# A hybrid attention and convolution layer on eight cores: the depthwise convolution as 16-channel by 8-shift matmuls that give two time steps a column

## The chip, the cores and the metric

One Trainium2 chip, 8 NeuronCores. Every core works on its own 2048 of the 16384 time steps (plus a halo of 128 in front of them); the cores exchange nothing. The metric is the device time of the slowest core in microseconds (us). About 0.3% (3 us) is what a measurement of this kernel can tell from no change.

## The reference, cut to what matters

```python
h = rms_norm(x, pre_norm_g)
p = h @ w_in + b_in                      # 2048 -> 5376 columns
q, k, v, g_attn, glu_val, glu_gate, g_conv = split(p)
attn = sliding_window_attention(partial_rope(q), partial_rope(k), v, sinks) * silu(g_attn)
# conformer_conv, 1024 channels:
c = glu_val * sigmoid(glu_gate)
c = depthwise_causal_conv(c, w_dw) + b_dw          # 31 taps along time, each channel by itself
c = silu(layer_norm(c, ln_g, ln_b))                # over the 1024 channels
conv = (c @ w_pw + b_pw) * silu(g_conv)
x = x + rms_norm(concat([attn, conv]) @ w_out + b_out, post_norm_g)
```

## The kernel before

Each core goes through its 2048 time steps in two superblocks (s = 0 and 1) of 1024. A superblock has these stages, in this order: norm and transposes, q/k/v projections, the attention gate (L899), **the GLU stage** (loop at L1123), the conv gate with the layer norm beside it (gconv, L1157; ln_chunk, L1207), the pointwise matmuls (L1245) and the output projection (L1276).

In the GLU stage the loop runs over eight groups of 128 channels, c = 0 to 7. One pass of it does for group c the GLU matmuls in three pieces of the time axis (glu_group: value L944, gate L954; ScalarE evicts them at L947 and L957, VectorE multiplies them at L962), stores the 1056 products of every channel to a scratch in DRAM (conv_store) and loads them back in a shuffled form (conv_shuffle), and does the convolution of the group before, c - 1 (conv_taps, L992). In that form the 128 partitions hold 32 channels by 4 shifts in time, so that one matmul with a weight block of 128 x 32 adds 4 taps for 32 channels, and four such matmuls stand beside each other in the array. Eight steps of 4 taps make 32 taps, for each half of 512 time steps: 64 matmuls for each group (L998). The weight blocks are diagonal pieces that VectorE builds (make_diag, L979). ScalarE evicts a half with the bias (L1005) and squares it (L1014); GpSimd adds both to the running sums for the layer norm (L1015, L1017).

Attention is woven into the same loop. `tick()` (L1112) is called four times in a pass; on even ticks it issues, for units of 128 queries by 8 heads, in this order: the product of probabilities and values of a unit three back (att_o, L1094, VectorE L1099), the normalization of the last unit (att_n: VectorE L1068 and L1070, GpSimd L1071), and the scores of a new unit (att_s: TensorE L1030; VectorE copy L1036, maximum L1044, small operations L1047 and L1050). On odd ticks it masks transposed probabilities (att_t, VectorE L1082, twice). The eight exponentials of a unit and that of the sink (att_e, ScalarE L1057, L1063) are issued within the next glu_group, four behind the value eviction L947 and four behind the gate eviction L957. So a pass has two units: **unit A**, scored behind the second glu_group, whose exponentials stand in the third; and **unit B**, scored behind the convolution, whose exponentials stand in the first glu_group of the next pass. There is one set of four PSUM banks for scores, so the next scores wait for the exponentials of the last unit. Every engine works through its own queue in the order in which the program issues; nothing reorders it.

```python
for c in range(8):
    glu_group(c, 0); tick()          # exponentials of unit B; masks
    glu_group(c, 1); tick()          # scores of unit A
    glu_group(c, 2); glu_fin(c); conv_store(c); tick()   # exponentials of unit A; masks
    make_diag(c)
    if c > 0: conv_taps(c - 1, 0); conv_taps(c - 1, 1)
    conv_shuffle(c); tick()          # scores of unit B
```

Behind the loop come gconv(0), gconv(1), the convolution of the last group and gconv(2), then the statistics (L1190 to L1204) and, beside gconv(3) to gconv(7), ln_chunk for the eight channel groups: for each of two halves of 512 time steps a subtraction (L1211) and a multiplication (L1214) on VectorE and a Silu on ScalarE (L1217). The first group of pointwise matmuls (L1245) contracts over all eight of them.

## Time and profile before

| what | us |
|---|---|
| median of 3 runs (lowest, highest) | 1062.01 (1059.55, 1062.65) |
| profiled execution, span of the slowest core (2); the page gives no other time of its own for it | 1058.9 |
| spans of the eight cores | 1049.1 to 1058.9 |
| busy: TensorE, VectorE, ScalarE, GpSimd | 1007.3, 545.9, 402.8, 215.1 |
| GLU stage, superblock 0 and 1 (from its first scores to gconv) | 168 to 342, 683 to 849 |
| conv gate and layer norm | 342 to 405, 849 to 912 |

Times of the trace count from the start of the span. A busy TensorE counts the time in which at least one matmul is under way, so it does not tell whether the engine could have gone faster.

### The profile page before, as it was taken

How to read it: one execution, taken by the hardware profiler on the slowest of the kernel's cores; microseconds unless marked ns; L12 is line 12 of the kernel's file. 1: busy time of each engine (PE TensorE's matmuls, PEld its weight loads, DVE VectorE, ACT ScalarE, POOL GpSimd, SP SyncE). 2: the span in 40 equal slices, each digit the busy share in tenths (PEclk: the TensorE clock that was granted, in tenths of full speed). 3: DMA queues.
4: the chain of work that ended last, by engine and by line, in shares of the span. 5: the costliest groups of instructions: out<-in, count | busy, mean ns of one | idle time of the engine just before them, and what ended most of it. 6: DMA issues, size and time to landing. Idle time of an engine off the chain costs nothing.

```text
span 1058.9 us, 17240 instructions; the slowest of 8 cores (1049.1 to 1058.9 us)
## 1 busy us (share of the span) xinstructions
PE 1007.3 (95%) x6625; PEld 534.6 (50%) x6682; DVE 545.9 (52%) x921; ACT 402.8 (38%) x999; POOL 215.1 (20%) x216
## 2 busy tenths in 40 slices
PE   4899999898999999999999999989999899999996
PEld 2785445454555444445544644455566544444443
DVE  5475203576767294267545640146777638433334
ACT  4441123564565362045321221255665545302112
POOL 1180000244444400000000000013454450000000
PEclk9999999998999999999999999999999999999999
DMA  8968544598898889978597423376788976983435
GB/s 220 229 151 143 100 80 85 127 192 161 172 211 175 178 185 169 235 176 200 102 145 155 80 41 69 71 171 151 172 195 181 214 171 144 185 163 63 77 71 109
DMA packets 68402, 156.69 MB, mean 148 GB/s; under 512 B 45681, under 2 KB 46065, under 8 KB 57969
## 3 DMA queue, kind: packets, MB, share of 16 engines
q0 software_dynamic: 8928, 80.74, 43.6%
q1 hardware_dynamic: 59394, 74.85, 27.4%
q8 instruction: 54, 0.88, 0.3%
q14 instruction: 26, 0.21, 0.1%
HBM read 188.99 MB, written 36.83 MB: 213 GB/s over the span
## 4 chain that ended last, share of the span: by engine, by line
PE 68%; DVE 13%; ACT 7%; DMA 6%; issue 3%; POOL 2%; SPq 0%; ACTq 0%; DVEq 0%
PE psum L1276 19%; PE psum L899 10%; PE psum L1157 10%; PE psum L1245 5%; PE psum L668 5%; ACT arena L1057 5%; DMA arena<-arena 4%; PE psum L944 3%; PE psum L954 3%; DMA arena<-x_ext 2%; DVE arena L1044 2%; DVE psum L1036 2%; PE psum L664 2%; PE psum L651 2%; DVE arena L1082 2%
## 5 line engine op out<-in xcount | busy, mean ns | idle before, releaser
L1276 PE MATMUL psum<-arena 128*128 128x512 bf16 x939 | 207.2, 379 | 1.1
L1276 PEld LDWEIGHTS psum<-arena 128*128 128x128 bf16 x960 | 93.6, 98 | 111.4
L944 PE MATMUL psum<-arena 128*128 128x352 bf16 (+1 forms) x768 | 125.6, 318 | 0.0
L954 PE MATMUL psum<-arena 128*128 128x352 bf16 (+1 forms) x768 | 120.7, 310 | 0.0
L1057 ACT ACTIVATE arena<-psum,arena 128x128 f32<-128x128 f32 x256 | 94.0, 367 | 55.4 <-DVE arena L1047 37.3
L1157 PE MATMUL psum<-arena 128*128 128x512 bf16 x498 | 110.1, 379 | 1.2 <-issue 0.5
L899 PE MATMUL psum<-arena 128*128 128x512 bf16 x502 | 110.5, 379 | 0.5
L944 PEld LDWEIGHTS psum<-arena 128*128 128x128 bf16 x768 | 74.2, 100 | 44.6 <-issue 7.1
L1036 DVE COPY_PREDICATED psum<-arena,psum 128x1024 f32<-128x1024 uint16 x32 | 38.7, 1210 | 109.6 <-PE psum L1030 109.6
L954 PEld LDWEIGHTS psum<-arena 128*128 128x128 bf16 x768 | 75.1, 98 | 37.7
L1294 ACT ACTIVATE arena<-arena 128x2048 bf16<-128x2048 f32 x15 | 28.6, 1909 | 152.2 <-DVE arena L1279 152.2
L1071 POOL TENSOR_TENSOR arena<-arena 128x1024 bf16<-128x1024 f32 x32 | 60.5, 1890 | 119.4 <-DVE arena L1070 119.4
L1157 PEld LDWEIGHTS psum<-arena 128*128 128x128 bf16 x512 | 49.8, 98 | 61.4 <-issue 2.4
L1279 DVE TENSOR_TENSOR arena<-psum,arena 128x512 f32<-128x512 f32 x60 | 41.3, 689 | 76.2 <-PE psum L1276 66.8
L899 PEld LDWEIGHTS psum<-arena 128*128 128x128 bf16 x512 | 50.0, 98 | 59.9
L962 DVE SCALAR_TENSOR_TENSOR arena<-arena 128x352 bf16<-128x352 f32 (+1 forms) x48 | 24.9, 520 | 101.0 <-ACT arena L957 101.0
L152 POOL DMA_DIRECT2D arena<-w_in x33 | 18.6, 570 | 230.0 <-PE psum L899 108.8
L998 PE MATMUL psum<-arena 128*32 128x512 bf16 x1024 | 58.4, 379 | 0.0
L668 PE MATMUL psum<-arena 128*128 128x512 bf16 x249 | 56.2, 379 | 1.4 <-ACT arena L828 0.8
L1245 PE MATMUL psum<-arena 128*128 128x512 bf16 x252 | 55.4, 379 | 0.2
L947 ACT ACTIVATE arena<-psum,arena 128x352 f32<-128x352 f32 (+1 forms) x48 | 26.1, 545 | 76.5 <-PE psum L944 74.3
L527 ACT ACTIVATE arena<-arena 128x2048 bf16<-128x2048 f32 x17 | 32.5, 1912 | 57.8 <-DMA arena<-x_ext 57.8
(143 smaller groups left out, 1265.8 us busy)
## 6 DMA issues: line engine op xcount, KB each, us to landing
arena<-w_in POOLq DMA_DIRECT2D x12, 2048.0 KB, 15.8
arena<-x_ext SPq DMA_DIRECT2D x18, 1024.0 KB, 12.2
arena<-w_in POOLq DMA_DIRECT2D x15, 1024.0 KB, 10.3
out<-arena POOLq DMA_DIRECT2D x15, 1024.0 KB, 8.2
arena<-w_out POOLq DMA_DIRECT2D x6, 2048.0 KB, 19.7
scr<-arena SPq DMA_DIRECT2D x16, 264.0 KB, 3.0
arena<-scr SPq DMA_DIRECT2D x16, 264.0 KB, 4.1
arena<-scr SPq DMA_DIRECT2D x16, 263.8 KB, 5.6
```

What stands on the lines that cost most here:

```text
L668: cx.op('pe', lambda e, k=k: e.matmul(out=bank[b], lhsT=xv[:, k, c0:c0 + 128], rhs=wq.ap[:, k, :], start=(k == 0), stop=(k == 15)), R=[wq, ...
L899: cx.op('pe', lambda e, k=k, b=b, c0=c0, c=c: e.matmul(out=bank[b], lhsT=wga[c // 4].ap[:, k, (c % 4) * 128:(c % 4 + 1) * 128], rhs=xv[:, ...
L944: cx.op('pe', lambda e, k=k: e.matmul(out=bank[bv][:, 0:n], lhsT=wbuf.ap[:, k, o:o + 128], rhs=xv[:, k, st:st + n], start=(k == 0), stop=( ...
L954: cx.op('pe', lambda e, k=k: e.matmul(out=bank[bg][:, 0:n], lhsT=wbuf.ap[:, k, o + 128:o + 256], rhs=xv[:, k, st:st + n], start=(k == 0), ...
L998: cx.op('pe', lambda e, m=m, g=g, o=o: e.matmul(out=bank[by][32 * g:32 * (g + 1), :], lhsT=dg.ap[:, m, g, :], rhs=rs.ap[:, g, o:o + 512], ...
L1036: cx.op('dve', lambda e: e.copy_predicated(out=SV[:, :, 0, :], mask=msel_u.unsqueeze(1).broadcast_to([128, 8, 128]), data=SV[:, :, 1, :]), ...
L1057: cx.op('act', lambda e, h=h: e.activation(out=eu.ap[:, h, :], in_=SV[:, h, 0, :], func=AF.Exp, scale=0.125, bias=st["nm"].ap[:, h:h + 1], ...
L1071: cx.op('pool', lambda e: e.tensor_tensor(out=pu.ap, in0=eu.ap, in1=st["rden"].ap.unsqueeze(2).broadcast_to([128, 8, 128]), op=ALU.mult), ...
L1157: cx.op('pe', lambda e, k=k, b=b, c0=c0: e.matmul(out=bank[b], lhsT=wgc[c // 4].ap[:, k, (c % 4) * 128:(c % 4 + 1) * 128], rhs=xv[:, k, c0 ...
L1245: cx.op('pe', lambda e, k=k, b=b, t2=t2, c2=c2: e.matmul(out=bank[b], lhsT=wpw[c2 // 4].ap[:, k, (c2 % 4) * 128:(c2 % 4 + 1) * 128], rhs=z ...
L1276: cx.op('pe', lambda e, k=k: e.matmul(out=bank[b], lhsT=MIX.ap[:, k, j * 128:(j + 1) * 128], rhs=wo[n][k][0].ap[:, wo[n][k][1], :], start= ...
L1279: cx.op('dve', lambda e: e.tensor_tensor(out=y.ap[:, n * 512:(n + 1) * 512], in0=bank[b], in1=bout.ap[:, n * 512:(n + 1) * 512], op=ALU.ad ...
```

## The change

The partitions of the shuffled form now hold 16 channels by 8 shifts in time. A weight block is still 128 x 32, but its 32 columns are 16 channels by two phases: the same eight shifts, with the taps moved by one step, give the output at two neighbouring time steps. Four steps instead of eight cover the 32 taps, and a matmul of 512 columns covers 1024 time steps: 32 matmuls for each channel group instead of 64 (conv_mm, two sets of 16, h = 0 and 1).

- The GLU product is written in two planes, even and odd time steps; the store, the tail and the shuffle follow (eight loads of 16 partitions in place of four of 32).
- A column set h holds, of every 32 partitions, 16 with the channels of one phase and 16 with the other. For each of the two outputs (even steps p = 0, odd steps p = 1) ScalarE evicts set 0 with a scale that is 1 on the partitions that belong there and 0 elsewhere, and VectorE adds set 1, multiplied by the complement (L1027). In p = 1 the channels lie swapped by 16 partitions within each 32; constants are given swapped (C_BDW1 and others), and behind the layer norm a STREAM_SHUFFLE on VectorE swaps them back, in ln_chunk.
- make_diag goes to GpSimd. Squares and sums become conv_sums, issued one pass later, behind glu_group(c, 0).
- The pointwise eviction writes every second time step. The masks for attention come by a DMA that casts, in place of a VectorE copy.

```diff
@@ glu_group
                 cx.op('dve', lambda e: e.scalar_tensor_tensor(
-                    out=hg.ap[:, h0:h0 + n], in0=u.ap[:, 0:n], scalar=1.0, in1=v.ap[:, 0:n], op0=ALU.add, op1=ALU.mult),
+                    out=hg.ap[:, :, h0 // 2:(h0 + n) // 2], in0=u.ap[:, 0:n].rearrange("p (t b) -> p b t", b=2),
+                    scalar=1.0, in1=v.ap[:, 0:n].rearrange("p (t b) -> p b t", b=2), op0=ALU.add, op1=ALU.mult),
                     R=[u, v], W=[hg])
...
             def make_diag(c):
                 dg = diag[c % 2]
-                cx.op('dve', lambda e: e.tensor_tensor(
...
+                cx.op('pool', lambda e: e.tensor_tensor(
+                    out=dg.ap.rearrange("p g m (k c) -> p (g m k) c", c=16),
+                    in0=cp[:, C_EYE:C_EYE + 16].unsqueeze(1).broadcast_to([128, 64, 16]),
+                    in1=cp[:, C_WDW + c * 64:C_WDW + (c + 1) * 64].unsqueeze(2).broadcast_to([128, 64, 16]),
+                    op=ALU.mult), R=[cpb_], W=[dg])
...
             def conv_shuffle(c):
-                for i in range(4):
...
+                for i in range(8):
+                    cx.dma('sp', rs.ap[16 * i:16 * (i + 1), :, 0:NSH - 3],
+                           scr[c % 2].rearrange("(g p) b n -> p g b n", p=16)[:, :, i % 2, i // 2:i // 2 + NSH - 3],
+                           s_rs, R=[scr_t[c % 2]], W=[rs], group=True)
...
+            def conv_mm(c, h):
                 dg = diag[c % 2]
                 by = nbank()
...
+                for m in range(4):
+                    for q in range(4):
+                        cx.op('pe', lambda e, m=m, q=q: e.matmul(
+                            out=bank[by][32 * q:32 * (q + 1), :], lhsT=dg.ap[:, 2 * q + h, m, :],
+                            rhs=rs.ap[:, 2 * q + h, 1 + 4 * m:513 + 4 * m], start=(m == 0), stop=(m == 3),
+                            tile_position=(0, 32 * q)), R=[dg, rs], W=[BK[by]])
+                return by
...
+            def conv_taps(c):
+                bx = conv_mm(c, 0)
+                for p in range(2):
+                    ysl = yT[c][p]
+                    cb = (C_BDW, C_BDW1)[p]
+                    cx.op('act', lambda e, ysl=ysl, p=p, cb=cb: e.activation(
+                        out=ysl.ap, in_=bank[bx], func=AF.Identity, scale=half(p, 0), bias=cp[:, cb + c:cb + c + 1]),
+                        R=[BK[bx], cpa], W=[ysl])
+                bz = conv_mm(c, 1)
+                for p in range(2):
+                    ysl = yT[c][p]
+                    cx.op('dve', lambda e, ysl=ysl, p=p: e.scalar_tensor_tensor(
+                        out=ysl.ap, in0=bank[bz], scalar=half(p, 1), in1=ysl.ap, op0=ALU.mult, op1=ALU.add),
+                        R=[BK[bz], cpa, ysl], W=[ysl])
+
+            def conv_sums(c):
+                for p in range(2):
...
+                        cx.op('act', lambda e, sb_=sb_, ysl=ysl: e.activation(out=sb_.ap, in_=ysl.ap, func=AF.Square),
+                              R=[ysl], W=[sb_])
+                        cx.op('pool', lambda e, yss=yss, ysl=ysl: e.tensor_tensor(out=yss.ap, in0=yss.ap, in1=ysl.ap, op=ALU.add),
+                              R=[ysl, yss], W=[yss])
+                        cx.op('pool', lambda e, qss=qss, sb_=sb_: e.tensor_tensor(out=qss.ap, in0=qss.ap, in1=sb_.ap, op=ALU.add),
+                              R=[sb_, qss], W=[qss])
...
             for c in range(8):
                 glu_group(c, 0)
+                if c > 1:
+                    conv_sums(c - 2)
                 tick()
                 glu_group(c, 1)
...
                 make_diag(c)
                 if c > 0:
-                    conv_taps(c - 1, 0)
-                    conv_taps(c - 1, 1)
+                    conv_taps(c - 1)
                 conv_shuffle(c)
...
             gconv(0)
+            conv_sums(6)
             tick()
             wgc[1] = wload(w_in, 4864, R=[rs])
             gconv(1)
             tick()
-            conv_taps(7, 0)
-            conv_taps(7, 1)
+            conv_taps(7)
+            conv_sums(7)
             tick()
...
@@ ln_chunk
+                    if t2:
+                        cx.op('dve', lambda e, zsl=zsl: e.stream_shuffle(
+                            out=zsl.bitcast(F32), in_=zsl.bitcast(F32), mask=SWAP), R=[zT[c]], W=[zT[c]])
...
-                    msl = mixc[8 + c2].ap[:, t2 * 512:(t2 + 1) * 512]
+                    msl = mixc[8 + c2].ap.rearrange("p (u b) -> p b u", b=2)[:, t2, :]
```

Three places where the order of instructions moves follow; the bracket names the semaphores that a row waits for (es_ an engine, ds_ a DMA).

VectorE, superblock 1, a pass with c of 2 or more, from the third GLU product to the score copy of unit B (L1027 the blends, L1128 the att_o product, L1097 and L1099 the normalization, L1065 the score copy, by the lines of the changed kernel). Before:

```order
L962 SCALAR_TENSOR_TENSOR arena<-arena 128x320 [waits es_act]
L1082 TENSOR_TENSOR arena<-arena 128x1024 [waits ds_pt1]
L1082 TENSOR_TENSOR arena<-arena 128x1024 [waits es_dve]
L979 TENSOR_TENSOR arena<-arena 128x1024
L1099 TENSOR_TENSOR arena<-psum,arena 128x4x128 [waits es_pe]
L1068 TENSOR_TENSOR arena<-arena 128x8 [waits es_act]
L1070 RECIPROCAL arena<-arena 128x8 [waits es_dve]
L1036 COPY_PREDICATED psum<-arena,psum 128x8x128 [waits es_pe]
```

After:

```order
L968 SCALAR_TENSOR_TENSOR arena<-arena 128x2x160 [waits es_act]
L1111 TENSOR_TENSOR arena<-arena 128x1024 [waits ds_pt1]
L1111 TENSOR_TENSOR arena<-arena 128x1024 [waits es_dve]
L1027 SCALAR_TENSOR_TENSOR arena<-psum,arena 128x512 [waits es_pe,es_act]
L1027 SCALAR_TENSOR_TENSOR arena<-psum,arena 128x512 [waits es_act]
L1128 TENSOR_TENSOR arena<-psum,arena 128x4x128 [waits es_pe]
L1097 TENSOR_TENSOR arena<-arena 128x8
L1099 RECIPROCAL arena<-arena 128x8 [waits es_dve]
L1065 COPY_PREDICATED psum<-arena,psum 128x8x128 [waits es_pe]
```

The weight blocks, which waited for nothing, are gone; in their place stand two blends that wait for TensorE and for ScalarE's evictions.

ScalarE, the same pass, from the gate eviction of the first GLU group to the value eviction of the third (L1042 the squares). Before:

```order
L957 ACTIVATE arena<-psum,arena 128x352 [waits es_pe]
L1057 ACTIVATE arena<-psum,arena 128x128 [waits es_act] x4
L1063 ACTIVATE arena<-arena 128x8 [waits es_dve]
L947 ACTIVATE arena<-psum,arena 128x352 [waits es_pe]
L957 ACTIVATE arena<-psum,arena 128x352 [waits es_pe]
L947 ACTIVATE arena<-psum,arena 128x320 [waits es_pe]
```

After:

```order
L963 ACTIVATE arena<-psum,arena 128x352 [waits es_pe]
L1086 ACTIVATE arena<-psum,arena 128x128 [waits es_act] x4
L1092 ACTIVATE arena<-arena 128x8 [waits es_dve]
L1042 ACTIVATE arena<-arena 128x512 x2
L953 ACTIVATE arena<-psum,arena 128x352 [waits es_pe]
L963 ACTIVATE arena<-psum,arena 128x352 [waits es_pe]
L953 ACTIVATE arena<-psum,arena 128x320 [waits es_pe]
```

Two squares now stand between the exponentials of unit B and the evictions of the second GLU group; before, they stood behind the conv evictions.

GpSimd, the same pass, from the tail copy of one pass to that of the next (L986 the weight blocks, L1100 the normalization, L1044 and L1046 the sums). Before:

```order
L975 COPY arena<-arena 128x32 [waits es_dve]
L1015 TENSOR_TENSOR arena<-arena 128x512 [waits es_act]
L1017 TENSOR_TENSOR arena<-arena 128x512 [waits es_act]
L1015 TENSOR_TENSOR arena<-arena 128x512 [waits es_act]
L1017 TENSOR_TENSOR arena<-arena 128x512 [waits es_act]
L1071 TENSOR_TENSOR arena<-arena 128x1024 [waits es_dve]
L152 DMA arena<-w_in 128x4096
L1071 TENSOR_TENSOR arena<-arena 128x1024 [waits es_dve]
```

After:

```order
L982 COPY arena<-arena 128x2x16 [waits es_dve]
L986 TENSOR_TENSOR arena<-arena 128x1024
L1100 TENSOR_TENSOR arena<-arena 128x1024 [waits es_dve]
L1044 TENSOR_TENSOR arena<-arena 128x512 [waits es_pool]
L1046 TENSOR_TENSOR arena<-arena 128x512 [waits es_act]
L1044 TENSOR_TENSOR arena<-arena 128x512
L1046 TENSOR_TENSOR arena<-arena 128x512 [waits es_act]
L152 DMA arena<-w_in 128x4096
L1100 TENSOR_TENSOR arena<-arena 128x1024 [waits es_dve]
```

The four sums and the weight load behind them moved from ahead of unit A's normalization to behind it.

## Rows read from the trace of the kernel before

**Rows 1.** The head of the page and its part 1.

```profile
span 1058.9 us, 17240 instructions; the slowest of 8 cores (1049.1 to 1058.9 us)
...
PE 1007.3 (95%) x6625; PEld 534.6 (50%) x6682; DVE 545.9 (52%) x921; ACT 402.8 (38%) x999; POOL 215.1 (20%) x216
```

**Rows 2.** Timeline of TensorE (start, length, line): convolutions of passes 1 and 7, a wait.

```profile
206.07 3.65 PE L998 MATMUL psum<-arena 128*32 128x512 bf16 x64
...
337.44 3.65 PE L998 MATMUL psum<-arena 128*32 128x512 bf16 x64
...
720.23 3.65 PE L998 MATMUL psum<-arena 128*32 128x512 bf16 x64
...
764.35 0.40 PE L1094 MATMUL psum<-arena 128*32 128x512 bf16 x4 [0.30 <-DVE arena L1082]
...
844.10 3.65 PE L998 MATMUL psum<-arena 128*32 128x512 bf16 x64
```

**Rows 3.** The chain of waits within 743 to 790 us (start, length, what).

```profile
750.08 0.47 ACT arena L1057 x2
...
755.65 0.53 DVE arena L962
...
764.20 1.14 DVE arena L979
765.33 0.60 DVE arena L1099
765.93 0.56 DVE arena L1068
...
769.14 1.03 DVE arena L1047
...
770.32 0.47 ACT arena L1057 x2
```

**Rows 4.** Timeline of ScalarE around two convolutions: evictions and a square.

```profile
744.88 0.63 ACT L1014 ACTIVATE arena<-arena 128x512 f32<-128x512 f32 x1
745.41 0.67 ACT L1005 ACTIVATE arena<-psum,arena 128x512 f32<-128x512 f32 x1
...
764.35 0.68 ACT L1005 ACTIVATE arena<-psum,arena 128x512 f32<-128x512 f32 x1
```

**Rows 5.** Timeline of GpSimd: one of the sums.

```profile
768.88 1.26 POOL L1017 TENSOR_TENSOR arena<-arena 128x512 f32<-128x512 f32 x1
```

**Rows 6.** L1047 by its line: count, shortest/median/longest ns.

```profile
L1047 DVE SCALAR_TENSOR_TENSOR arena<-arena x32: 166/168/1649, 173.4 to 843.5; 128x8 f32<-128x8 f32 x32
```

**Rows 7.** Groups by line and shape: count, busy us, mean ns, idle before.

```profile
L1071 POOL TENSOR_TENSOR arena<-arena 128x1024 bf16<-128x1024 f32 x32 | 60.5, 1890 | 119.4 <-DVE arena L1070 119.4
...
L1250 DVE SCALAR_TENSOR_TENSOR arena<-psum,arena 128x512 bf16<-128x512 f32 x32 | 24.0, 750 | 42.9 <-PE psum L1245 42.9
```

**Rows 8.** Timelines of the layer norm, superblock 0: VectorE (first, last), ScalarE, TensorE.

```profile
379.42 0.63 DVE L1211 TENSOR_TENSOR arena<-arena 128x512 f32<-128x512 f32 x1
...
400.00 0.69 DVE L1214 TENSOR_TENSOR arena<-arena 128x512 f32<-128x512 f32 x1
...
384.90 0.81 ACT L1217 ACTIVATE arena<-arena 128x512 bf16<-128x512 f32 x1 [0.33 <-DVE arena L1214]
...
405.51 6.85 PE L1245 MATMUL psum<-arena 128*128 128x512 bf16 x31
```

**Rows 9.** Timeline of TensorE around its longest wait in the GLU stage.

```profile
253.15 0.62 PE L1094 MATMUL psum<-arena 128*32 128x512 bf16 x4 [2.83 <-DVE arena L1082]
...
256.34 4.31 PE L944 MATMUL psum<-arena 128*128 128x352 bf16 x16
260.49 2.55 PE L954 MATMUL psum<-arena 128*128 128x352 bf16 x16
```

**Rows 10.** Busy us of PE, PEld, DVE, ACT, POOL; then granted clock, DMA share.

```profile
253.00:275.00 22.00, 20.79 (x152) 11.67 (x156) 15.02 (x22) 8.39 (x32) 9.30 (x6) 0.84 0.93 186
```

**Rows 11.** Part 6 of the page: weight halves, count, size, median us to landing.

```profile
arena<-w_in POOLq DMA_DIRECT2D x15, 1024.0 KB, 10.3
```

116 lines of the change are left out of this document (58 added, 58 removed).

## The prediction

> **What bounds the kernel now.** I read the page first: TensorE is busy 95% of the span, VectorE 52% and ScalarE 38% [rows 1], which reads like a kernel bound by matmuls, and the change halves one kind of them. Then I read TensorE's timeline in the GLU stage, where the convolution stands: from one pass to the next it waits only 0.30 us, for VectorE's mask product L1082 [rows 2]. That short wait decides the case, since it says that TensorE, full as it is, is the one that follows. So the third view was the chain of waits over two passes of superblock 1. It never touches TensorE: from the exponentials of unit B (750.08) over the GLU product L962, the scores' copy, maximum and L1047 to the exponentials of unit A, back over VectorE (L1082, L979, L1099, L1068, L1047) to the next exponentials of unit B at 770.32 [rows 3]. That loop, ScalarE and VectorE in turn, takes 20.24 us, and TensorE's own work in a pass is just 0.30 us less. What the change does to this loop decides, not what it does to TensorE.
>
> The length of the stage I take from convolution to convolution: from pass 1 to pass 7 it is 131.37 us in superblock 0 (206.07 to 337.44) and 123.87 us in superblock 1 (720.23 to 844.10) [rows 2], six passes each. Superblock 1 is six loops of 20.24 (121.4) and 2.4 us of waits; superblock 0 has 10 us of waits, the longest before 253.15 [rows 9].
>
> **TensorE's part.** Sixteen convolutions of 3.65 us [rows 2] become half as long: 1.83 us each, 29.2 us over the kernel. In the GLU stage that falls into a wait; only the two behind gconv(1), where TensorE is dense, can give 1.83 us each.
>
> **The loop, link by link.** (a) From unit B's to unit A's exponentials. Two squares now stand on ScalarE ahead of the evictions that L962 waits for. One costs 0.53 us from start to start (744.88 to 745.41) [rows 4], so L962 comes 1.06 us later, as long as ScalarE has no idle time there, and the chain shows none. Then GpSimd. L1047, eight elements with two operands in SBUF, takes 0.17 us as a rule and 1.03 us at 769.14; there it ends at 770.17, within 0.03 us of the end of the sum that began at 768.88 [rows 3, 5, 6]. So such an operation waits until the running GpSimd instruction is over. The sums now run just here: the first follows the first square, and each takes 1.26 us, so by the same clock L962 meets the second (wait 1.1 us), and L1068 the last one (about 0.65 us). L962 never stood beside GpSimd before, so its price is bounded: below 0, above one sum for each of the two, 2.5 us; I take 1.75, since L962 is of L1047's kind (SCALAR_TENSOR_TENSOR with two SBUF operands). Link (a) grows by 2.8 us, bounds 1.06 and 3.6.
>
> The Trainium skill, SBUF — State Buffer, section "SBUF: two separate sides", says that VectorE and GpSimd hold a shared port pair exclusively for a whole instruction, and counts among its users a VectorE operation with two SBUF inputs against a GpSimd operation that reads SBUF. L1047 agrees (1.03 against 0.17 us); by that rule L962 would wait in full, by the rows alone the lower bound is open, and that case is a rival below.
>
> (b) From unit A's to the next unit B's exponentials. L979 leaves VectorE: L1099 started 1.13 us behind it [rows 3]. In its place the first blend waits for ScalarE's eviction, which starts at 764.35, behind the exponentials of unit A, and takes 0.68 us [rows 4]; two blends, priced like L1250 at 0.75 us [rows 7], bring L1099 to 764.35 + 0.68 + 0.07 + 1.4 = 766.4 instead of 765.33. With no sum beside it, L1068 should take 0.16 instead of 0.56 [rows 3]. L1047 then meets unit A's normalization (1.89 us [rows 7]) and the sum behind it and ends 0.3 us later than now. Link (b) grows by 0.3 us; without any such wait it would shrink by 0.2. The weight blocks on GpSimd have 1024 outputs like L1071; at 1.89 us they are over before L1068 comes, and even at 3 us.
>
> The loop becomes 20.24 + 2.8 + 0.3 = 23.3 us. Six passes are 140: **+16** in superblock 1 and **+9** in superblock 0, where the old waits go, because the transposes of probabilities start earlier (GpSimd's sums no longer stand ahead of unit B's normalization). Where the stall goes: TensorE now waits about 5 us ahead of unit B's scores in each pass. After such a wait it came back slow: 16 matmuls took 4.31 us, the next 16 2.55, and the granted clock of that stretch is 0.84 [rows 9, 10], so part of it was at 1.2 GHz in place of 2.4. These 1.76 us lie within the loop's slack in the passes, but not behind the last, where gconv(0) is dense work: **+1.8** for each superblock.
>
> **Layer norm.** VectorE does eight groups from 379.42 to 400.69, 2.66 us each; TensorE comes to L1245 at 405.51 [rows 8], 4.8 us later, so it waits for nothing. Now a STREAM_SHUFFLE stands behind each second Silu, in VectorE's queue, and the next group waits behind it: a handover of 0.15, the Silu's 0.81 [rows 8], another 0.05, and the shuffle. The trace has none; for 256 elements I take the middle, 0.42 us, between 0.17 (eight elements, L1047 [rows 6]) and 0.69 (512 elements, L1214 [rows 8]). A group takes 4.1 us, eight 32.7: the last is ready at 412.1, and with the shorter convolution ahead at 410.3. TensorE would be at L1245 at 403.7, and the eighth matmul of its first group needs the last one: it ends at 410.6 in place of 407.2, **+3.4**, and restarts slow, +1.8 as above: **+5.2** for each superblock (bounds +3 and +7).
>
> The Trainium skill, VectorE: DVE Perf Modes, section "The perf-mode tier table", gives a STREAM_SHUFFLE some 2400 ns for 2048 elements; for 256 an estimate from it is 0.3 us, and the sum would be 2 us less. No row here shows one.
>
> **At no cost:** the eight shuffle loads (four before) have most of a pass until the next convolution; the strided eviction of L1250's successor is hidden under the eight matmuls for each (31 take 6.85 us, so eight 1.8 [rows 8]); the masks' DMA lies among the weight loads of the first stage; the plane-wise GLU product is taken at the old 0.53 us [rows 3]. The halves of the weights of 1 MB are now issued behind the sums, by the clock of link (a) 5 us behind unit B's exponentials; a half that the next pass needs then has some 10 us left, and lands after a median of 10.3 [rows 11]. I take that as just in time; late is a rival.
>
> **Sum:** 16 + 9 + 2 x 1.8 + 2 x 5.2 = 39. The profiled span is 1058.9 us [rows 1], 3.1 below the median of 1062.0; I carry that over: 1098 from the span, 1101 from the median. Since nearly every uncertain term was taken towards its upper bound, I say **1098**.
>
> **Rivals.**
> - *GpSimd does not hold L962 and L1068 up.* The loop is then 20.24 + 1.06 - 0.2 = 21.1: 126.6 for six passes, +3 and -5 us. With 3.6 and 10.4 as above: **1074**. For it: no row shows L962 beside GpSimd. Against it: L1047's 1.03 us. 23%.
> - *TensorE bounds after all, and the change is faster.* If VectorE and ScalarE catch up within the time that the shorter convolution opens, all 29.2 us come off: 1062.0 - 29.2 = **1033**. It decides itself at a loop of 20.24 us: below that, every pass gains. It would need the squares to slip into idle time of ScalarE and the blends not to wait. For it: TensorE's 95%, and its work per pass is within 0.3 us of the loop. Against it: the chain has no TensorE in it. 10%.
> - *The weight halves come too late.* Three halves in each superblock are needed within about 10 us; 3 us of wait for each, nothing hidden, is 18 us on top: **1116**. For it: the median landing of 10.3 us [rows 11] leaves no reserve. Against it: the loop has slack for TensorE in the same place. 10%.
> - *The change doesn't do what it says or cancels:* the 16 matmuls of a set don't stand beside each other and convolution stays at 3.65 us, while the loop and layer norm keep to their lower bounds (-2 for the loop, 3.6 for the restarts, no shuffle stall): about **1064**. 5%.
>
> **How the numbers follow.** The forecast has 52%, with a range of its own of 1086 to 1110 (bounds of links and layer norm). The range of 8 in 10 takes in the lock-free loop and the cancelled case, and the late weights in part: 1064 to 1112. Below lie 10%, above some 6%. What a measurement can tell from no change is 0.3%, 3 us: faster 0.10, same 0.05, slower 0.85.
>
> **What would show it.** Convolutions of about 1.8 us; from pass 1 to pass 7 some 140 us in both superblocks; in each pass a wait of some 5 us of TensorE ahead of unit B's scores, ended by ScalarE's exponentials or VectorE, and a first GLU group of 4.3 us behind it; L962's successor at 1 us and more in the second GLU group; a wait of 4 to 5 us within the first group of pointwise matmuls, ended by the shuffle. I would be wrong if the loop stays at 20 us or below, if the GLU product is never stretched, or if the pointwise matmuls start without a wait.

## The result, and the profile after

The changed kernel takes **1124.06 us** (median), the kernel before 1060.98 in the same rounds: a ratio of 1.0592, 95% interval 1.0572 to 1.0611, 63 us slower. The forecast was 1098, slower, in a range up to 1112. The direction held, the size did not. Medians are of all executions; some of these ran slower, with the cores of a die at a lower granted clock, and the ratios, and the gains and losses named behind them, leave those out.

The head of the page and part 1, against [rows 1]:

```profile
span 1122.7 us, 16404 instructions; the slowest of 8 cores (1113.9 to 1122.7 us)
...
PE 1012.5 (90%) x6170; PEld 528.3 (47%) x6170; DVE 566.9 (50%) x968; ACT 403.9 (36%) x999; POOL 243.2 (22%) x233
```

TensorE shows 455 matmuls fewer (the change takes out 512; the trace lacks some records) and is busy 5 us longer; its mean granted clock is 0.962 in place of 0.990. Where the 63.8 us of the two spans lie, from TensorE's timelines (the start of one kind of matmul to the start of the next; passes 1 to 7 as in [rows 2]):

| stretch | before | after | difference | forecast |
|---|---|---|---|---|
| passes 1 to 7, superblock 0 | 131.4 | 148.0 | +16.6 | +9 |
| passes 1 to 7, superblock 1 | 123.9 | 144.6 | +20.7 | +16 |
| last convolution of the passes to gconv(0), both | 9.6 | 14.0 | +4.4 | 0 |
| gconv and sums up to the pointwise matmuls, both | 126.7 | 127.0 | +0.3 | 0 (3.6 - 3.7) |
| pointwise matmuls, both | 55.3 | 70.3 | +15.1 | +14.1 |
| output projection of superblock 0 | 117.9 | 123.1 | +5.2 | 0 |
| before pass 1 of superblock 0 | 206.1 | 208.0 | +1.9 | 0 |

The forecast's terms stand here where the time would show them. The restarts of 1.8 us behind the last pass and the 3.7 us that the two shorter convolutions behind gconv(1) give back both fall between gconv(0) and the pointwise matmuls. The +3.4 of the layer norm is what was left of a stall of 5.2 us after one of those 1.83 us was taken off; with the restart of 1.8 that is 7.0 for each superblock.

One pass of the GLU stage. First TensorE's timeline (start, length, line, count, wait ahead and what ended it):

```profile
280.50 1.92 PE L1006 MATMUL psum<-arena 128*32 128x512 bf16 x32
285.12 0.40 PE L1123 MATMUL psum<-arena 128*32 128x512 bf16 x4 [2.71 <-DVE arena L1111]
287.62 0.62 PE L1123 MATMUL psum<-arena 128*32 128x512 bf16 x4 [2.10 <-DVE arena L1111]
...
289.14 4.86 PE L950 MATMUL psum<-arena 128*128 128x352 bf16 x16
...
307.05 1.92 PE L1006 MATMUL psum<-arena 128*32 128x512 bf16 x32
```

The convolution is halved, as forecast: 32 matmuls in 1.92 us. But there are two waits now, both for L1111, the product of probabilities and masks (L1082 before), and both ahead of the attention output L1123, not of unit B's scores. Behind them the first 16 matmuls of the next pass, by which the text measures its first GLU group, take 4.86 us in place of 2.55; the granted clock is 0.52 from 289.1 to 294.0 and 1.00 from 295 to 300. The second wait, of 1.9 to 2.1 us, stands in every pass. VectorE and then GpSimd in the same stretch:

```profile
283.59 0.53 DVE L968 SCALAR_TENSOR_TENSOR arena<-arena 128x352 bf16<-128x352 f32 x1 [2.54 <-ACT arena L963]
...
284.30 3.18 DVE L1111 TENSOR_TENSOR arena<-arena 128x1024 bf16<-128x1024 bf16 x2
287.40 1.40 DVE L1027 SCALAR_TENSOR_TENSOR arena<-psum,arena 128x512 f32<-128x512 f32 x2
...
301.84 0.83 DVE L968 SCALAR_TENSOR_TENSOR arena<-arena 128x352 bf16<-128x352 f32 x1 [2.78 <-ACT arena L963]
302.59 0.68 DVE L1128 TENSOR_TENSOR arena<-psum,arena 128x512 bf16<-128x512 f32 x1
303.19 0.63 DVE L1097 TENSOR_TENSOR arena<-arena 128x8 f32<-128x8 f32 x1
```

```profile
285.01 1.92 POOL L986 TENSOR_TENSOR arena<-arena 128x1024 bf16<-128x1024 f32 x1
...
302.25 1.55 POOL L1046 TENSOR_TENSOR arena<-arena 128x512 f32<-128x512 f32 x1
```

The two mask products take 3.18 us together; the pair at 297.65, with GpSimd idle, takes 1.41. The weight block L986 begins on GpSimd at 285.01, when the first is done, and ends at 286.93; the second, 2.46 us long, ends half a microsecond behind it. So the price that the forecast had put at nothing stands here: 2.46 in place of 0.69, 1.77 us, on the path to TensorE.

The chain of waits of this kernel (800 to 851 us; start, length, what) shows the loop that this path belongs to, against [rows 3]:

```profile
803.88 2.47 DVE arena L1111
...
806.49 0.62 PE psum L1123 x3
807.11 0.97 PE psum L1059 x8
808.08 4.77 PE psum L950 x16
...
820.69 1.11 DVE arena L968
821.80 0.60 DVE arena L1128
822.40 0.56 DVE arena L1097
...
829.62 2.47 DVE arena L1111
```

It goes from the held-up mask product over the attention output, unit B's scores and TensorE's first two GLU groups to the second GLU product, unit A's scores and exponentials, the third product and the mask products again: 25.7 us here, 24.5 the next time. TensorE, which the chain before never touched, now has half of it. The hold-ups of L968 and L1097 by the sums lie on it too, the squares do not.

What TensorE waited for (us in all, times, longest), against 10.6 us for L1082 before:

```profile
PE psum L1123 <- DVE arena L1111: 57.6, 28, 2.7
PE psum L1281 <- DVE arena L1255: 11.3, 4, 3.7
...
PE psum L556 <- DVE arena L543: 3.2, 2, 2.1
```

The second row is the swap's stall at the pointwise matmuls; TensorE's timeline and VectorE's, against [rows 8]:

```profile
426.93 1.46 PE L1281 MATMUL psum<-arena 128*128 128x512 bf16 x6
430.33 0.38 PE L1281 MATMUL psum<-arena 128*128 128x512 bf16 x1 [1.94 <-DVE arena L1255]
434.40 27.65 PE L1281 MATMUL psum<-arena 128*128 128x512 bf16 x121 [3.70 <-DVE arena L1255]
```

```profile
429.75 0.43 DVE L1255 STREAM_SHUFFLE arena<-arena 128x256 f32<-128x256 f32 x1
...
433.82 0.43 DVE L1255 STREAM_SHUFFLE arena<-arena 128x256 f32<-128x256 f32 x1
```

A group of the layer norm takes 4.07 us (433.82 - 429.75; forecast 4.1), a swap 0.43 (0.42).

### The profile page after: what moved, and what is told of

Read it like the earlier page. It is cut to its first block, busy times and chain, and to the rows that moved or that the text cites. A ratio compares the mean times of both kernels' runs of the same rounds, so it can differ in the third digit from the quotient of the medians.

```text
span 1122.7 us, 16404 instructions; the slowest of 8 cores (1113.9 to 1122.7 us)
## 1 busy us (share of the span) xinstructions
PE 1012.5 (90%) x6170; PEld 528.3 (47%) x6170; DVE 566.9 (50%) x968; ACT 403.9 (36%) x999; POOL 243.2 (22%) x233
## 4 chain that ended last, share of the span: by engine, by line
PE 59%; DVE 20%; ACT 9%; DMA 6%; issue 4%; POOL 1%; SPq 0%; ACTq 0%; DVEq 0%; POOLq 0%
PE psum L1312 16%; PE psum L905 10%; PE psum L950 7%; PE psum L960 5%; PE psum L672 5%; PE psum L1187 4%; ACT arena L1086 4%; DMA arena<-x_ext 4%; DVE arena L1111 3%; DMA arena<-w_out 3%; PE psum L1281 3%; DVE arena L1073 2%; DVE psum L1065 2%; PE psum L668 2%; DVE arena L1245 2%
## 5 line engine op out<-in xcount | busy, mean ns | idle before, releaser
L1312 PE MATMUL psum<-arena 128*128 128x512 bf16 x960 | 210.5, 381 | 0.0
L1312 PEld LDWEIGHTS psum<-arena 128*128 128x128 bf16 x960 | 94.1, 98 | 112.6 <-issue 2.2
L950 PE MATMUL psum<-arena 128*128 128x352 bf16 (+1 forms) x768 | 139.5, 341 | 0.0
L960 PE MATMUL psum<-arena 128*128 128x352 bf16 (+1 forms) x768 | 120.8, 310 | 0.0
L1187 PE MATMUL psum<-arena 128*128 128x512 bf16 x512 | 114.0, 385 | 0.8 <-ACT arena L1021 0.8
L905 PE MATMUL psum<-arena 128*128 128x512 bf16 x512 | 111.0, 379 | 0.0
L950 PEld LDWEIGHTS psum<-arena 128*128 128x128 bf16 x768 | 78.7, 106 | 54.4 <-issue 8.4
L968 DVE SCALAR_TENSOR_TENSOR arena<-arena 128x352 bf16<-128x352 f32 (+1 forms) x48 | 29.5, 615 | 136.9 <-ACT arena L963 136.9
L1065 DVE COPY_PREDICATED psum<-arena,psum 128x1024 f32<-128x1024 uint16 x32 | 38.7, 1208 | 109.4 <-PE psum L1059 109.4
L960 PEld LDWEIGHTS psum<-arena 128*128 128x128 bf16 x768 | 75.4, 98 | 38.4
L1330 ACT ACTIVATE arena<-arena 128x2048 bf16<-128x2048 f32 x15 | 28.6, 1909 | 152.8 <-DVE arena L1315 152.8
L1100 POOL TENSOR_TENSOR arena<-arena 128x1024 bf16<-128x1024 f32 x32 | 61.4, 1920 | 92.2 <-DVE arena L1099 92.0
L1187 PEld LDWEIGHTS psum<-arena 128*128 128x128 bf16 x512 | 50.3, 99 | 64.7 <-issue 7.0
L905 PEld LDWEIGHTS psum<-arena 128*128 128x128 bf16 x512 | 50.0, 98 | 59.9
L1123 PE MATMUL psum<-arena 128*32 128x512 bf16 x256 | 24.2, 415 | 57.6 <-DVE arena L1111 57.6
L1111 DVE TENSOR_TENSOR arena<-arena 128x1024 bf16<-128x1024 bf16 x64 | 75.2, 1174 | 1.1
L1281 PE MATMUL psum<-arena 128*128 128x512 bf16 x256 | 59.4, 394 | 11.3 <-DVE arena L1255 11.3
L152 POOL DMA_DIRECT2D arena<-w_in x33 | 18.6, 569 | 224.1 <-PE psum L905 108.8
L672 PE MATMUL psum<-arena 128*128 128x512 bf16 x256 | 56.9, 379 | 0.8 <-ACT arena L832 0.8
```

The source lines that it names most:

```text
L672: cx.op('pe', lambda e, k=k: e.matmul(out=bank[b], lhsT=xv[:, k, c0:c0 + 128], rhs=wq.ap[:, k, :], start=(k == 0), stop=(k == 15)), R=[wq, ...
L905: cx.op('pe', lambda e, k=k, b=b, c0=c0, c=c: e.matmul(out=bank[b], lhsT=wga[c // 4].ap[:, k, (c % 4) * 128:(c % 4 + 1) * 128], rhs=xv[:, ...
L950: cx.op('pe', lambda e, k=k: e.matmul(out=bank[bv][:, 0:n], lhsT=wbuf.ap[:, k, o:o + 128], rhs=xv[:, k, st:st + n], start=(k == 0), stop=( ...
L960: cx.op('pe', lambda e, k=k: e.matmul(out=bank[bg][:, 0:n], lhsT=wbuf.ap[:, k, o + 128:o + 256], rhs=xv[:, k, st:st + n], start=(k == 0), ...
L1065: cx.op('dve', lambda e: e.copy_predicated(out=SV[:, :, 0, :], mask=msel_u.unsqueeze(1).broadcast_to([128, 8, 128]), data=SV[:, :, 1, :]), ...
L1100: cx.op('pool', lambda e: e.tensor_tensor(out=pu.ap, in0=eu.ap, in1=st["rden"].ap.unsqueeze(2).broadcast_to([128, 8, 128]), op=ALU.mult), ...
```

## The experiments

The theories: 1, the weight block on GpSimd alone makes the loss; 2, the late squares and sums do, as predicted; 3, the loop runs through TensorE's first two GLU groups; 4, there are two loops of nearly the same length. In brackets: the length of passes 1 to 7 in superblock 0 and 1, from the timelines (before 131.4 and 123.9, after 148.0 and 144.6). The expectations name the two units the other way about from the run with the mask products ahead on; the text here keeps to "The kernel before": unit A is scored behind the second GLU group, unit B behind the convolution.

**Parts of the change, one by one, in the kernel before.** First the weight block on GpSimd:

```diff
-                cx.op('dve', lambda e: e.tensor_tensor(
+                cx.op('pool', lambda e: e.tensor_tensor(
                     out=dg.ap, in0=cp[:, C_EYE4:C_EYE4 + 32]...
```

> The kernel before with one part of the change alone: its weight blocks are made on GpSimd, in the same place. Theory 1 (the block on GpSimd holds up the second mask product): L1082 in the third group takes 2.4 us in place of 0.7, TensorE's waits for it rise from 10.6 to over 30 us, each pass is 1.2 to 2 us longer: 1078 to 1090 us. Theory 2 (delayed sums set the loop, blocks are hidden): VectorE loses 1.2 us of work on the chain of waits, 1045 to 1062 us.

1097.07 us against 1062.61, ratio 1.0311 (1.0282 to 1.0340): **+33 us**, more than theory 1 asked for [137.5 and 137.3]. VectorE, GpSimd and TensorE:

```profile
258.23 2.44 DVE L1082 TENSOR_TENSOR arena<-arena 128x1024 bf16<-128x1024 bf16 x1
```

```profile
258.22 1.90 POOL L979 TENSOR_TENSOR arena<-arena 128x1024 bf16<-128x1024 f32 x1
```

```profile
260.82 0.40 PE L1094 MATMUL psum<-arena 128*32 128x512 bf16 x4 [2.07 <-DVE arena L1082]
261.15 0.61 PE L1030 MATMUL psum<-arena 64*128 64x256 bf16 x8
261.70 4.24 PE L944 MATMUL psum<-arena 128*128 128x352 bf16 x16
```

The mask product is held for 1.75 of the block's 1.90 us, although the convolution is as long as ever. The first GLU group behind the wait takes 4.24 us here; it takes 4.0 to 4.2 in four of the twelve passes and 2.56 in the others.

Then squares and sums behind the next first GLU group:

```diff
                 glu_group(c, 0)
+                if c > 1:
+                    conv_sums(c - 2)
                 tick()
```

> The kernel before with one part of the change alone: squares and sums come behind the first GLU group of the next pass. Theory 2, the prediction's link (a): squares 1.06 us ahead of the eviction, the second GLU product and the sum L1068 held up by GpSimd, 2.8 us for each of 14 passes less the waits that go: 1085 to 1105 us. Theory 3 (only the weight block and the restart behind it lengthen the pass): within 1055 to 1070 us.

1076.75 us, ratio 1.0147 (1.0109 to 1.0186): **+16 us** [132.4 and 129.8], between the two. Link (a) is there; VectorE, ScalarE (the two squares) and GpSimd in superblock 1:

```profile
808.66 1.51 DVE L962 SCALAR_TENSOR_TENSOR arena<-arena 128x352 bf16<-128x352 f32 x1 [2.10 <-ACT arena L957]
...
810.70 0.64 DVE L1073 TENSOR_TENSOR arena<-arena 128x8 f32<-128x8 f32 x1
```

```profile
806.60 1.14 ACT L1018 ACTIVATE arena<-arena 128x512 f32<-128x512 f32 x2
```

```profile
808.52 1.27 POOL L1020 TENSOR_TENSOR arena<-arena 128x512 f32<-128x512 f32 x1
809.75 1.56 POOL L1022 TENSOR_TENSOR arena<-arena 128x512 f32<-128x512 f32 x1
```

Then the halving alone:

```diff
-                for m in range(8):
+                for m in range(4):
```

> The kernel before with half of the convolution's matmuls (four of the eight groups of taps are left out, so half of the convolution isn't computed), all else as it was: what the halving alone is worth. Theory 4 (both loops leave convolution to TensorE's idle time): the passes stay at 20.2 to 20.6 us, only the two convolutions behind gconv(1) and, in superblock 0, some waits count: 1050 to 1060 us. Rival (TensorE bounds): 29 us less, 1033 us.

1064.01 us, ratio 1.0018 (0.9994 to 1.0042): **nothing** [133.4 and 126.1]. This kernel leaves out half of the taps, so it computes another convolution; TensorE's waits for L1082 grew from 10.6 to 31.1 us. TensorE's time in convolution was worth nothing in this stage; theory 4's passes of 20.2 to 20.6 us came out at 22.2 and 21.0, which is left open.

**The same parts, undone one by one in the changed kernel.** The weight block back on VectorE:

```diff
-                cx.op('pool', lambda e: e.tensor_tensor(
+                cx.op('dve', lambda e: e.tensor_tensor(
                     out=dg.ap.rearrange("p g m (k c) -> p (g m k) c", c=16),
```

> The changed kernel with one part undone: the weight blocks of the convolution (L986) are made on VectorE again, in the same place. Theory 1 (the block on GpSimd, 1.92 us, holds up the second mask product L1111, and TensorE behind it): in the third GLU group both mask products take 0.7 us again, TensorE's 2.09 us of wait between the two halves of L1123 shrink to about 0.3, waits for L1111 fall from 57.6 to some 20 us, and each of 14 passes gains 1.8 to 2.8 us: 1085 to 1099 us. Theory 2 (as predicted: the delayed squares and sums set the loop, by L968 and L1097): they stay as they are, and VectorE gets 1.2 us more work: 1119 to 1129 us.

1120.09 us, ratio 1.0534 (1.0499 to 1.0569): 5 us, at the edge of theory 2's range, though the part costs 33 where it is added alone [144.2 and 140.5]. The waits between the halves of L1123 went to 0.33 us as theory 1 says, and the passes gave 8 us back. But between gconv(0) and the pointwise matmuls 10 us are lost (137.0 for 127.0), where weights now come late (columns as above):

```profile
PE psum L1123 <- DVE arena L1111: 41.8, 27, 4.2
...
PE psum L1187 <- DMA arena<-w_in: 6.2, 2, 3.5
PE psum L950 <- DMA arena<-w_in: 5.5, 3, 2.7
```

Squares and sums back behind their convolution:

```diff
                 if c > 0:
                     conv_taps(c - 1)
+                    conv_sums(c - 1)
```

> The changed kernel with one part undone: squares and sums stand right behind the evictions and blends of their convolution again, and not behind the first GLU group of the next pass. Theory 2 (they set the loop): the squares' 1.06 us and the hold-ups of L968 and L1097 go, 2.3 us for each of 14 passes, less what the sums cost beside the scores' chain: about 1092 us. Theory 1 (the weight block is the cause): L968 in the second group returns from 0.83 to 0.53 us and L1097 from 0.62 to 0.15, 0.8 us a pass at most, and TensorE's waits for the mask products stay above 45 us: 1113 to 1124 us.

1114.47 us, ratio 1.0490 (1.0465 to 1.0515): 10 us [142.8 and 140.3], at the good end of theory 1; added alone, the part costs 16. The call behind glu_group(c, 0) is gone in this kernel. Neither part alone gives back in the kernel's time what it costs there.

The mask products ahead of the third GLU product:

```diff
+                if gi == 2:
+                    tick()
                 cx.op('dve', lambda e: e.scalar_tensor_tensor(
                     out=hg.ap[:, :, h0 // 2:(h0 + n) // 2], ...
```

> The changed kernel with one thing moved: VectorE makes unit B's mask products (L1111) ahead of the GLU product of the third group, and not behind it. Theory 3 (the loop runs through TensorE: first and second GLU group, product, scores of unit B, exponentials, product, mask products, attention output, scores of unit A; what lies on it is the weight block's hold-up of the second mask product and the slow restart of TensorE that follows): both go from the loop, TensorE's waits at L1123 fall from 57.6 to under 15 us, a pass gets 2 to 3.5 us shorter, 1075 to 1096 us. Theory 2 (delayed sums, VectorE): the wait moves to the scores of unit A and the pass stays at 23 us and more, 1110 to 1124 us.

1122.40 us, ratio 1.0576 (1.0534 to 1.0618), its runs between 1111 and 1126 [141.2 and 136.9]; the tick() behind conv_store is gone. On the whole that can't be told from no gain. In the profiled execution, of 1111 us, the passes gave 14 us, but 9 were lost between gconv(0) and the pointwise matmuls (135.6 for 127.0), where weights come late. The waits at the attention output fell to 7.3 us, and the wait went to the scores of unit B, behind unit A's exponentials, as theory 2 has it:

```profile
PE psum L1061 <- ACT arena L1088: 27.4, 27, 2.2
...
PE psum L1188 <- DMA arena<-w_in: 8.7, 2, 6.2
PE psum L1125 <- DVE arena L1113: 7.3, 19, 0.7
```

A pass is now the predicted loop, to the length: unit A's exponentials start at 794.87, 818.42 and 841.70, 23.6 and 23.3 us apart. The squares (1.14 us) stand in it, and held up are the second GLU product (L970 here), the sum behind it (L1099) and L1078; VectorE's timeline:

```profile
804.94 0.81 DVE L1078 SCALAR_TENSOR_TENSOR arena<-arena 128x8 f32<-128x8 f32 x1
...
812.78 1.51 DVE L970 SCALAR_TENSOR_TENSOR arena<-arena 128x352 bf16<-128x352 f32 x1 [2.37 <-ACT arena L963]
...
814.82 0.63 DVE L1099 TENSOR_TENSOR arena<-arena 128x8 f32<-128x8 f32 x1
```

Hence theory 4: the predicted loop and a second one, the chain shown above with GpSimd's hold-up and TensorE's restart in it, stand side by side, and in the passes taking one away shows the other.

Every convolution issued twice:

```diff
-                for m in range(4):
+                for m in (0, 1, 2, 3, 0, 1, 2, 3):
```

> The changed kernel with every convolution's matmuls issued twice (the second set writes the same result again), so TensorE has its 3.8 us of convolution back and waits that much less. Theory 3 (part of the pass is TensorE's restart at the lower clock behind 4 us of waiting): the first GLU group behind the wait takes 2.6 to 3.3 in place of 3.2 to 4.9 us, and although TensorE has 31 us more to do the kernel gets 10 to 25 us faster: 1099 to 1114 us. Rival (the first group's slowness has nothing to do with the wait, or is hidden): 1120 to 1130 us.

1125.67 us, ratio 1.0608 (1.0590 to 1.0625) [146.2 and 144.5]: by the time the rival is right. 31 us more of matmuls cost 1.6. In the pass shown the first wait of the pair shrinks to 0.6 us, the one for the block stays at 2.09, and the first group behind it still takes 3.8:

```profile
824.37 3.65 PE L1006 MATMUL psum<-arena 128*32 128x512 bf16 x64
828.65 0.40 PE L1123 MATMUL psum<-arena 128*32 128x512 bf16 x4 [0.63 <-DVE arena L1111]
831.14 0.40 PE L1123 MATMUL psum<-arena 128*32 128x512 bf16 x4 [2.09 <-DVE arena L1111]
...
832.43 3.78 PE L950 MATMUL psum<-arena 128*128 128x352 bf16 x16
```

The restart isn't hidden, though. In four of the twelve passes the first group takes 2.56 us, and these are the shortest (21.9 to 23.1 us); in the other eight it takes 3.3 to 4.6, and they are 23.5 to 27.1 long. So it is in the changed kernel: 21.7 and 22.1 us in the two passes with a first group of 2.56, 24.0 to 26.6 in the other ten.

**The swap one chunk later.**

```diff
-                    if t2:
-                        cx.op('dve', lambda e, zsl=zsl: e.stream_shuffle(...
+                    if t2:
+                        lagged.append((c, zsl))
+                        if len(lagged) > 1:
+                            ln_swap()
```

> The changed kernel with each swap of halves (STREAM_SHUFFLE L1255) issued one chunk of the layer norm later, behind the next chunk's subtractions and products. Theory 1 (the swap's wait for the Silu stalls VectorE's queue; w_out's and the next rows' loads are late only behind it): a group takes 3.0 us in place of 4.07, the waits of 11.3 us within the first pointwise group go, the pointwise stage returns from 34.96 and 35.39 to about 27.7 us, the output stage of superblock 0 from 123.1 to 118 us: 1104 us. Theory 2 (the loads are late by themselves): TensorE's waits of 3.2 us at L556 stay, about 1109 us.

1110.47 us, ratio 1.0457 (1.0434 to 1.0481): 13.6 us. A group takes 2.99 us, the pointwise matmuls start without a wait and take 27.6 us. The output projection keeps its 3.6 us of waits at L556: theory 2, these loads are late by themselves. Why is left open; one candidate, not tried by itself, is a trigger of gate weights that now stands behind the sums on GpSimd (13.4 us behind gconv(0), 10.3 before).

**Both loops at once.** Scores of unit A first, mask products ahead of the third GLU product, blends behind unit B's maximum, swaps later, and the smaller moves that the expectation names:

```diff
+                att_s(n // 2)
+                stt()
+                if n >= 6:
+                    att_o((n - 6) // 2)
+                att_d((n - 2) // 2)
+                if n >= 6:
+                    att_t((n - 4) // 2)
...
                 tick()
+                if c > 0:
+                    conv_blend(c - 1, bz)
```

> The changed kernel in another order, so that neither loop keeps what the change put on it: scores of unit B ahead of the attention output and of the second GLU product; mask products ahead of the third GLU product; blends behind the scores' maximum of unit A; unit A's normalization between the two pairs of sums; weight halves triggered at the head of a pass, and the last gate weights ahead of the sums; swaps one chunk later. Theory 4 (two loops of nearly the same length, one through ScalarE and VectorE, one through TensorE's first two GLU groups and GpSimd's hold-up, so that taking away either alone shows little): a pass takes 19.2 us of the chain or 18.5 us of TensorE, with GpSimd's turns 19.5 to 20.5, layer norm and output stage give back 20 us: 1030 to 1055 us. Theory 2 (GpSimd's turns with VectorE set the pass in any order): 22 us and more a pass, 1070 to 1095 us.

1064.97 us, ratio 1.0029 (1.0006 to 1.0053) [130.6 and 128.1]: 59 us of the 63 are gone, so the order is what costs, not the work; but theory 4's 1055 is missed, and nothing is gained over before. Two waits are new:

```profile
PE psum L1008 <- DMA arena<-scr: 18.8, 11, 3.3
PE psum L950 <- DVE arena L1031: 10.3, 8, 2.7
```

An earlier form of it issued unit B's transposes ahead of the attention output that still reads that buffer, so that it computes with other probabilities:

> The changed kernel in another order: swaps one chunk later, scores of unit B ahead of the attention output on TensorE and ahead of the second GLU product on VectorE, mask products ahead of the third GLU product, blends behind the scores of unit A, squares between the halves of unit A's exponentials. Theory 3: the loop is first and second GLU group (10.2 us), scores (0.6), copy and maximum (2.7), exponentials and the eviction between them (5.1), scores (0.6): 19.2 us, with GpSimd's turns 19.5 to 20.5; layer norm and output stage give back 20 us: 1030 to 1055 us. Theory 2 (GpSimd's turns with VectorE set the pass whatever the order): 22 us and more a pass, 1070 to 1100 us.

1231.34 us, since TensorE waited 174 us for transposes; it tells neither theory.

With the weight block behind the second sums and the weight halves triggered behind the first (the new order of the calls, conditions left out):

```python
conv_add(c - 2, 0)
...
w_ = wload2(w_in, (3328, 3840, 4352)[(c - 2) // 2], c % 2)
...
att_n(2 * c)
...
conv_add(c - 2, 1)
make_diag(c)
```

> The reordered version of the change once more, with two of its remaining waits taken away: GpSimd makes the weight block behind the second pair of sums (it held up the division behind unit B's sum, L1110 1.38 us, and so the blends and the bank of the second GLU group), and the weight halves are triggered behind the first pair of sums and not at the head of the pass (there they ran beside the eight shuffle loads, whose landing went from 5.2 to 10.4 us, and the transposes, whose issue went from 1.3 to 5 us). Theory 4: TensorE's waits at L1008 (18.8 us) and at L950 (10.3 us) go to under 10 us together, a pass comes to 19.2 to 19.8 us: 1038 to 1052 us. Rival (the waits only move to the late weight halves or the transposes): 1058 to 1068 us.

1081.95 us, ratio 1.0187 (1.0156 to 1.0218): worse, past the rival. Passes of 18.6 to 21.4 us alternate with passes of 23 to 29, each of which ends with a wait of TensorE for the shuffle loads:

```profile
PE psum L1008 <- DMA arena<-scr: 30.8, 6, 7.6
```

The same with every convolution issued twice, by the edit shown above:

> The same order with every convolution's matmuls issued twice (the second set writes the same result again): what the halving itself is worth where neither loop holds TensorE. Theory 4 (TensorE is now near its bound): 1 to 2 us a convolution more than without the second set, 16 to 32 us. Rival (ScalarE's and VectorE's chain still sets the pass): under 6 us more.

1091.94 us, ratio 1.0285 (1.0260 to 1.0310): 10 us more for 31 us of matmuls, between the two ranges.

The halves triggered behind unit B's normalization (the two calls, att_n and wload2, change places):

> The second reordered version (weight block behind the second pair of sums), with one thing changed: the weight halves are triggered behind unit A's normalization, some 3 us later than there; the copies stand where the change has them. If the collision of weight half and shuffle loads is what makes every other pass 25 us long: TensorE's waits at L1008 fall from 30.8 to under 15 us and the kernel to 1060 to 1070 us. If it is the transposes and the copy of the same queue: 1078 to 1086 us as before.

1100.61 us, ratio 1.0366 (1.0336 to 1.0395): the waits at L1008 fell to 5.9 us, but TensorE waits 11.6 us for the halves at L950 and 28 for mask products, and VectorE 35 for transposes. Then the first reordered version with the block behind the second sums:

> The first reordered version (weight halves at the head of the pass, 1065 us) with the weight block alone moved, behind the second pair of sums. If the block's hold-up of L1110 and of the blends was what its passes lost at the second GLU group (10.3 us of waits at L950): 1050 to 1060 us. If the loads bound its passes: 1062 to 1070 us.

1068.22 us, ratio 1.0067 (1.0043 to 1.0090): the block's place gives nothing, the loads bound. Last, six copies of input rows moved out of the passes: in the version of 1082 us, in the same with the halves triggered behind unit B's normalization, and in the kernel before. Theory 5 says that with both loops open the DMA bounds every other pass:

```diff
                     drain()
+                if c in (2, 3, 5, 6):
+                    out_copy({2: 4, 3: 5, 5: 6, 6: 7}[c], [gateA[c]])
```

> The last order with one thing more: six of the eight copies of input rows to the output (1 MB each) leave the passes 2 to 7: four go to the gate stage, where the DMA engines stand still for half of the time, two to the passes 0 and 1, which load no weights. Theory 5 (with both loops open, DMA bounds every other pass: weight half, store, eight shuffle loads, transposes and copy together don't fit into 19 us): TensorE's waits of 30.8 us at L1008 for the shuffle loads fall to under 12, the passes that took 25 us come to 20: 1045 to 1060 us. Rival (the order of the queue, not the load, delays the shuffles): the waits stay above 25 us, 1072 to 1085 us.

> As the run with the copies moved, and the weight halves are triggered behind unit A's normalization, some 3 us later, when the shuffle loads are through. Theory 5: 3 us less of waits at L1008 in each of the six passes with a collision, unless the halves are late themselves: 1035 to 1055 us. Rival: waits of TensorE for w_in of 5 us and more in a superblock take it back, 1055 to 1070 us.

> The kernel before with the same six copies moved, as a control: what of a gain would come without the change. Its passes are set by the two loops and not by DMA: within 3 us of 1061 us by theory 4; if DMA bounds it as well, 1045 to 1055 us.

1100.44 us (ratio 1.0329, 1.0274 to 1.0384; its runs scatter by 20 us), 1083.93 (1.0188, 1.0162 to 1.0213) and, for the control, 1077.20 (1.0133, 1.0099 to 1.0168): all slower. The convolutions' waits for loads fell to 8.8 us in the first, but the first GLU group waits 5.5 us for its weights, and once TensorE waits 24 us for mask products. No version beats the kernel before; what would bound the change with its loads out of the way was not found.

## Why the prediction was right and wrong

- **What bounds (right, but half).** "What the change does to this loop decides, not what it does to TensorE": shown by the halving alone (ratio 1.0018) and the convolution issued twice (1.6 us). Missed: a second loop of nearly the same length, from unit B's scores over TensorE's first two GLU groups, the second product, unit A's scores and exponentials, the third product, the mask products and the attention output. Its signs were in [rows 2] (the wait for L1082 at 764.35) and [rows 9] (the longest wait, ended by the same line).
- **"The weight blocks on GpSimd ... are over before L1068 comes" (the step that failed).** The cover named was the wrong one: not L1068 but the second mask product starts with the block. It takes 2.46 in place of 0.69 us; alone, in the kernel before, the block costs 33 us. The rule of [rows 3, 5, 6], that a VectorE operation on two SBUF operands waits until GpSimd's instruction is over, was applied to L962, L1068 and L1047 and not to the mask product (L1082, after the change L1111), although the change puts the block beside it. The Trainium skill, SBUF — State Buffer, section "SBUF: two separate sides", names just this pair of users, and the trace agrees (1.77 us).
- **"These 1.76 us lie within the loop's slack in the passes" (failed).** The first GLU group is a link of the second loop. Behind the waits it takes 3.2 to 4.9 us, in all passes but the first of each superblock, and those two are the shortest. With hold-up and restart a pass is 24.7 and 24.1 us (148.0 and 144.6 by six), not 23.3. In superblock 0 the forecast also took the sums to have stood ahead of unit B's normalization; by the order on GpSimd it was unit A's.
- **Link (a) (right, but not what set the pass).** Squares 1.14 us (forecast 1.06). Where the sums come late in the kernel before, and with the mask products ahead, L962 or its successor grows by 0.98 in most passes (1.1), the sum behind it by 0.47 (0.65): 2.6 for 2.8. In the changed kernel itself L968 starts later within a sum (0.83 of 1.27 us into it at 301.84, 0.14 in the row at 808.66 above), and its hold-up is 0.3 to 0.6 us in nine of the ten passes that have one. With the other loop broken, the pass was 23.3 us (139.8 forecast for six; 141.2 and 136.9).
- **Layer norm (right).** Group and swap are as forecast; the stall is 5.64 us for 5.2, and with the restart the pointwise matmuls take 7.3 and 7.8 us more for 7.0. The 1.83 us of the shorter convolution show in superblock 1, where the stretch ahead of them is 0.3 us shorter with a slow gconv(0) in it (15.2 for 13.8), as forecast; in superblock 0 a wait of 0.84 us for L1021 takes them back. What was put at nothing is the wait behind the last convolution of the passes, +4.4 us: the same hold-up as in each pass. The Trainium skill, VectorE: DVE Perf Modes, section "The perf-mode tier table", led to an estimate of 0.3 us for a swap; the trace shows 0.43, and that decides.
- **Output projection (missed),** +5.2 us; its cause stays open.
- **Rivals.** *No hold-up* falls by L962's 1.51 us with the sums late and by L1097's 0.63 in the changed kernel. *TensorE bounds* falls by the halving, *cancels* by the convolution's 1.92 us. *Weight halves late*: no such wait in the changed kernel, but 12 and 14 us of them once a loop is shortened (block on VectorE, mask products first): "just in time" was so.
- **What the parts cost:** 33 for the block, 16 for the sums, 14 for the swaps, 0 for the halving, together 63. That this is the whole loss is in part luck, since stage by stage it doesn't add up: in passes 1 to 7 the block alone costs 20 us, the sums 7 and the halving 4, and all together 37; the rest of the 33 and the 16 lies in other stages. That nearly all of it goes with another order of the same work (1064.97 us) doesn't rest on this sum.

## What to carry to other kernels

When an engine waits 0.3 us in a loop of 20, look for every chain of that length, not for the one that the profile's chain names: a part that is undone alone shows only down to the next. For each instruction moved to GpSimd, list the VectorE instructions with two SBUF operands that will run beside it at its new place, and charge each with up to the whole length (here 1.77 of 1.92 us). A wait of TensorE in a loop can cost twice: with itself and with the slow matmuls behind it. Here these came back slow in all ten passes with 4.0 to 4.8 us of waits and in neither of the two with 3.3; with the block alone in the kernel before, in four of twelve.

## What the runs showed of the hardware

A VectorE operation that reads PSUM was not held up by GpSimd: the attention output's product L1128 (0.68 us at 302.59, beside a sum), where L1097 right behind it was (0.63 for 0.16). With the weight halves triggered at the head of the pass, a transpose took 2.9 to 5.6 us to issue on SyncE, in the changed kernel 1.2 to 1.8, and the shuffle loads' landing went from 5.5 to 10.4 us (over the whole kernel from 5.4 to 6.9); that the halves' transfers are the cause was not tried by itself. The DMA issues from 760 to 835 us, of the changed kernel and of that reordered version:

```profile
arena<-scr SPq DMA_DIRECT2D x27, 131.2 KB, 5.5
```

```profile
arena<-scr SPq DMA_DIRECT2D x24, 131.2 KB, 10.4
```
